# Hybrid decoder layer on eight cores: bias of near score tiles and the far triangle by VectorE instead of TensorE

### Which function is being tuned?

```python
def reference(x, ...):            # x: (8, 4096, 1024) float32, one layer
    x = x + 0.5 * swiglu(rms_norm(x, ffn1_norm_g), ffn1_w_gate, ffn1_w_up, ffn1_w_down)   # d_ff 2816
    proj = rms_norm(x, mix_norm_g) @ w_in
    z_a, q, k_c, v_c, k_s, v_s, k_w, v_w, g = jnp.split(proj, SPLIT_OFFSETS, axis=-1)
    y_a = gmlp_mixer(jax.nn.gelu(z_a), ...)      # gating inside chunks of 128 positions
    y_b = nsa_mixer(q, k_c, v_c, ...)            # 8 heads x 64, 2 groups of keys and values
    x = x + jnp.concatenate([y_a, y_b], axis=-1) @ w_out
    x = x + 0.5 * swiglu(rms_norm(x, ffn2_norm_g), ffn2_w_gate, ffn2_w_up, ffn2_w_down)
    return rms_norm(x, final_norm_g)

# nsa_mixer, for a chunk of 128 queries t: three branches, gated and summed
s_c = q @ kc.T * SCALE + rb[t5_bucket(t - cmp_end)]      # compressed blocks of keys
s_s = q @ kb.T * SCALE + rb[t5_bucket(t - s)]            # 16 selected blocks of 64 keys, s <= t
s_w = q @ kwb.T * SCALE + rb[t5_bucket(t - s)]           # window: 0 <= t - s < 512
o = gb[0] * softmax(s_c) @ vc + gb[1] * softmax(s_s) @ vb + gb[2] * softmax(s_w) @ vwb
```

### Which lines change?

The bias matmuls go. For a tile of the own chunk or the one before, VectorE adds the table to the scores as they leave PSUM (`tb`), into one of two float32 buffers in SBUF (the space of `vnb`), and ScalarE takes the exponentials from there two tiles later. The tables are turned once at the start by four matmuls (`flip`). For the window's farthest tile VectorE multiplies the exponentials by a triangle of ones and zeros (`tw`). `pv` of such tiles comes five tiles later instead of three; the order of tiles within a branch is changed, and block 0 gives one bank of the scores to the branch sums.

```diff
@@ -99,7 +99,7 @@
     j = np.arange(128)[None, :]
-    c["c_tw4"] = np.where(p > j, 0.0, -8.0 * BIG).astype(np.float32)
+    c["c_tw4"] = np.where(p > j, 1.0, 0.0).astype(np.float32)
     n = np.arange(256)[:, None]
@@ -228,11 +228,12 @@
 def win_tiles(c):
-    return [kt for kt in range(c - 4, c + 1) if kt >= 0]
+    return [kt for kt in (c - 1, c - 3, c, c - 4, c - 2) if kt >= 0]
 def sel_tiles(c):
-    return [kt for kt in (c - 1, c) if kt >= 0] + list(range(0, c - 1))
+    rest = list(range(0, c - 1))
+    return [kt for kt in rest[0:1] + [c - 1] + rest[1:2] + [c] + rest[2:] if kt >= 0]
@@ -348,7 +349,11 @@
         G[104 + 24 * i][1].append(("tabl", i // 2, i % 2))
-    G[224][1].extend([("tabs",), ("qf", 0)])
+    G[224][1].append(("tabs",))
+    for g in range(2):
+        G[228 + 4 * g][1].extend([("flip", g, ti) for ti in range(2)])
+        G[230 + 4 * g][1].extend([("flipped", g, ti) for ti in range(2)])
+    G[236][1].append(("qf", 0))
     return G
@@ -404,8 +409,15 @@
-    def __init__(self, c, g, kind, keys, first, last):
-        self.c, self.g, self.kind, self.keys, self.first, self.last = c, g, kind, keys, first, last
+    def __init__(self, c, g, kind, keys):
+        self.c, self.g, self.kind, self.keys = c, g, kind, keys
+        self.first = self.last = False
+    def near(self):
+        return self.kind != "c" and self.c - self.keys < 2
+    def far(self):
+        return self.kind == "w" and self.c - self.keys == 4
@@ -422,6 +434,9 @@
     lag = []
+    held = []
+    weighed = {}
+    banks = 2 if b else 3
     units = [(4 * b + i // 2, i % 2) for i in range(8)]
@@ -435,13 +450,33 @@
+    def held_back():
+        while held:
+            G[-1][1].append(("ex", held.pop(0)))
+    def finish(old):
+        for due in sorted(lag):
+            if due in lag and (TILES[due[1]].c, TILES[due[1]].g, TILES[due[1]].kind) == old:
+                lag.remove(due)
+                weigh(due[1])
...
         u = (tile.c, tile.g)
-        if tile.first:
-            opened.append(({"c": "oce", "w": "wtmp", "s": "stmp"}[tile.kind],) + u)
-            if len(opened) > 2:
-                settle(opened[-3])
+        if t in held:
+            held_back()
+        if u + (tile.kind,) not in weighed:
+            weighed[u + (tile.kind,)] = 0
+            tile.first = True
+            opened.append(u + (tile.kind,))
+            if tile.kind == "c":
+                finish((tile.c - 1, tile.g, "s"))
+            if len(opened) > banks:
+                old = opened[-1 - banks]
+                finish(old)
+                settle(({"c": "oce", "w": "wtmp", "s": "stmp"}[old[2]],) + old[0:2])
+        weighed[u + (tile.kind,)] += 1
+        tile.last = weighed[u + (tile.kind,)] == len({"c": cmp_tiles, "w": win_tiles, "s": sel_tiles}[tile.kind](tile.c))
         G.append((0.4, [("pv", t)]))
@@ -453,27 +488,39 @@
                 G[-1][1].extend(turned_after(waiting.pop(0)))
-        if len(lag) == 3:
-            weigh(lag.pop(0))
-        G[-1][1].append(("ex", t))
-        lag.append(t)
+        if TILES[t].near():
+            G[-1][1].append(("tb", t))
+        for due in sorted(lag):
+            if due[0] <= t and due in lag:
+                lag.remove(due)
+                weigh(due[1])
+        if TILES[t].near():
+            held.append(t)
+        else:
+            G[-1][1].append(("ex", t))
+            if TILES[t].far():
+                G[-1][1].append(("tw", t))
+        while held and held[0] <= t - 2:
+            G[-1][1].append(("ex", held.pop(0)))
+        lag.append((t + (5 if TILES[t].far() or TILES[t].near() else 3), t))
...
         cmps, wins = cmp_tiles(c), win_tiles(c)
-        return ([(c, g, "c", nt, i == 0, i == len(cmps) - 1) for i, nt in enumerate(cmps)]
-                + [(c, g, "w", kt, i == 0, i == len(wins) - 1) for i, kt in enumerate(wins)])
+        return [(c, g, "c", nt) for nt in cmps] + [(c, g, "w", kt) for kt in wins]
...
         sels = sel_tiles(c)
-        return [(c, g, "s", kt, i == 0, i == len(sels) - 1) for i, kt in enumerate(sels)]
+        return [(c, g, "s", kt) for kt in sels]
...
             return
-        while any((TILES[t].c, TILES[t].g, TILES[t].kind) == (*u, "c") for t in lag):
-            weigh(lag.pop(0))
+        for due in sorted(lag):
+            if due in lag and (TILES[due[1]].c, TILES[due[1]].g, TILES[due[1]].kind) == (*u, "c"):
+                lag.remove(due)
+                weigh(due[1])
         settle(("ns",) + u)
@@ -495,8 +542,10 @@
             tile(*what)
-    while lag:
-        weigh(lag.pop(0))
+    for due in sorted(lag):
+        if due in lag:
+            lag.remove(due)
+            weigh(due[1])
     settle()
@@ -599,7 +648,7 @@
                 A = rest
-            L += [("beside", "attention")] + last_turn(b, merged(A, attention_groups(b), 0.95)) + [("beside", "projection")]
+            L += [("beside", "attention", b)] + last_turn(b, merged(A, attention_groups(b), 0.95)) + [("beside", "projection")]
         L += between(b)
@@ -608,6 +657,8 @@
             A = spread_tokens(ffn_groups(FFN_IN_X[7]), 7)
+            A[73][1].remove(("act", FFN_IN_X[7], 8))
+            A[72][1].append(("act", FFN_IN_X[7], 8))
             rest = A[72:242] + [(0, [("dr", FFN_IN_X[7], 5)])]
@@ -621,7 +672,10 @@
 TILE_AT = {t: i for i, t in enumerate(TILE_ORDER)}
-LAST_OF = {(t.c, t.g, t.kind): i for i, t in enumerate(TILES) if t.last}
+LAST_OF = {(t.c, t.g, t.kind): i for i, t in enumerate(TILES)}
+NEAR = [i for i, t in enumerate(TILES) if t.near()]
+NEAR_AT = {t: i for i, t in enumerate(NEAR)}
+NEAR_BEFORE = dict(zip(NEAR[2:], NEAR))
@@ -698,7 +752,7 @@
     for _i, _w in enumerate(_later):
-        COPY_AT[_beside[2 * _i]] = _w
+        COPY_AT[_beside[9 * _i // 5]] = _w
 assert all(w in COPY_AT.values() for w in CAST if copied(w))
@@ -725,7 +779,8 @@
     th = [sb("th%d" % i, [128, 512], F32) for i in range(3)]
-    vnb = [sb("vnb%d" % i, [128, 512], BF16) for i in range(4)]
+    VN = sb("VN", [128, 4 * 512], BF16)
+    vnb = [VN[:, 512 * i:512 * i + 512] for i in range(4)]
     PT = [sb("PT%d" % i, [128, 512], BF16) for i in range(6)]
@@ -847,20 +902,10 @@
-    def bias_tables(tile):
-        g = tile.g
-        if tile.kind == "c":
-            return []
-        if tile.keys == tile.c:
-            return [(turned[:, :], TD[:, g, :, :])]
-        if tile.keys == tile.c - 1:
-            return [(turned[:, :], TS1[:, g, :, 0:112])]
-        if tile.kind == "w" and tile.keys == tile.c - 4:
-            return [(ident[:, :], TW4[:, :].unsqueeze(1).to_broadcast([128, 4, 128]))]
-        return []
+    def biased(t):
+        i = NEAR_AT[t] % 2
+        return VN[:, 1024 * i:1024 * i + 1024].bitcast(F32)
@@ -880,11 +925,14 @@
-        def beside(what):
+        def beside(what, b=None):
+            rings["S"], rings["O"] = ([2, 3, 4], [6, 7, 5]) if b == 0 else ([2, 3, 4, 5], [6, 7])
+            turn["O"] = 0
             rings["A"] = [0, 1] if what == "attention" else [1, 2, 0]
...
             turn["M"] = 0
+            turn["S"] = 1
@@ -903,6 +951,13 @@
+        def flip(g, ti):
+            claim(("flip", g, ti), 6 + ti, "tabs", g, ti, "turned")
+            q.wait_ge(*S["tabs"].at(g, ti))
+            q.wait_ge(*S["cpl"].all())
+            pe.matmul(psb[6 + ti][:, :], lhsT=turned[:, :], rhs=(TD, TS1)[ti][:, g, :, :].rearrange("p h q -> p (h q)"),
+                      start=True, stop=True).then_inc(*S["tabmm"].up(g, ti))
@@ -1065,7 +1120,7 @@
             b, ci, g = tile.c // 4, tile.c % 4, tile.g
-            claim(("sc", t), "S", "ex", t)
+            claim(("sc", t), "S", "tb" if tile.near() else "ex", t)
             bank = psb[bank_of["sc", t]]
@@ -1087,11 +1142,7 @@
                     lhsT = KW[g][:, 128 * kw:128 * kw + 128]
-            tabs = bias_tables(tile)
-            mm = pe.matmul(bank[:, :], lhsT=lhsT, rhs=rhs, start=True, stop=not tabs)
-            for ti, (rows, table) in enumerate(tabs):
-                mm = pe.matmul(bank[:, :].rearrange("p (h q) -> p h q", h=4)[:, :, 0:table.shape[2]], lhsT=rows, rhs=table, start=False, stop=ti == len(tabs) - 1)
-            mm.then_inc(*S["sc"].up(t))
+            pe.matmul(bank[:, :], lhsT=lhsT, rhs=rhs, start=True, stop=True).then_inc(*S["sc"].up(t))
@@ -1113,7 +1164,7 @@
             bank = psb[bank_of[use]]
-            q.wait_ge(*S["ex"].at(t))
+            q.wait_ge(*S["tw" if tile.far() else "ex"].at(t))
             for h in range(4):
@@ -1274,6 +1325,7 @@
                 q.wait_ge(*S["gmm"].at(b - 1, ci))
+                q.wait_ge(*S["ex"].at(max(t for t in NEAR if TILES[t].c == 4 * b - 1)))
             act.activation(out=vnb[ci][:], in_=vge[ci], func=AF.Square, accum_out=vsum[:, ci:ci + 1]).then_inc(*S["vss"].up(b, ci))
@@ -1321,6 +1373,10 @@
         def ex(t):
+            if TILES[t].near():
+                q.wait_ge(*S["tb"].at(t))
+                act.activation(out=PT[t % 6][:, :], in_=biased(t), func=AF.Exp, scale=0.125).then_inc(*S["ex"].up(t))
```

(24 more changed lines are left out.)

### What does the profiler show before the change?

How to read it: one execution, slowest core, us unless ns; L and a number is a source line. 1 busy time by engine, 2 the same in 40 slices (tenths; PEclk the granted TensorE clock), 3 DMA queues, 4 the chain that set the end, 5 groups by cost and what they waited for, 6 DMA issues and landing times.

```text
span 2944.6 us, 58310 instructions; the slowest of 8 cores (2916.9 to 2944.6 us)
## 1 busy us (share of the span) xinstructions
PE 2842.8 (97%) x18982; PEld 1397.5 (47%) x18982; DVE 1422.3 (48%) x3018; ACT 1520.2 (52%) x2793; POOL 293.7 (10%) x531
## 2 busy tenths in 40 slices
PE   6999999998999999999999999999999999999997
PEld 2344444453445544455445554455544555445543
DVE  4334644544446564644645445454364543543253
ACT  3125542454236652466426764277742688569831
POOL 4332323112110100001000010000100000000000
PEclk9999999999999999999999999999999999999999
DMA  9999989877686755435453354532455323432254
GB/s 170 179 183 194 191 164 167 187 156 209 143 179 151 164 165 175 130 95 173 147 159 101 88 184 126 169 93 83 158 152 159 96 79 106 149 97 60 70 173 126
DMA packets 217932, 423.54 MB, mean 144 GB/s; under 512 B 28771, under 2 KB 49123, under 8 KB 215692
## 3 DMA queue, kind: packets, MB, share of 16 engines
q1 hardware_dynamic: 159468, 286.86, 33.4%
q0 software_dynamic: 56208, 130.71, 23.6%
q10 hardware_dynamic: 1968, 2.25, 0.5%
HBM read 464.86 MB, written 60.36 MB: 178 GB/s over the span
## 4 chain that ended last, share of the span: by engine, by line
PE 85%; DMA 9%; DVE 3%; issue 2%; ACT 1%; POOL 0%; SPq 0%; DVEq 0%; ACTq 0%; POOLq 0%
PE psb L960 19%; PE psb L936 18%; PE psb L947 18%; PE psb L1091 10%; PE psb L1118 6%; PE psb L1144 3%; PE psb L974 3%; PE psb L1093 2%; PE psb L990 2%; DMA scr_wu<-W 1%; DMA W<-wfm 1%; DMA W<-scr_w 1%; PE psb L998 1%; DMA W<-scr_wg 1%; DMA W<-wo 1%
## 5 line engine op out<-in xcount | busy, mean ns | idle before, releaser
L1325 ACT ACTIVATE PT<-psb 128x512 bf16<-128x512 f32 x1452 | 818.8, 601 | 383.2 <-PE psb L1091 291.7
L936 PE MATMUL psb<-hF,W 128*128 128x512 bf16 x2640 | 705.7, 379 | 5.4 <-DMA W<-scr_wg 2.3
L947 PE MATMUL psb<-hF,W 128*128 128x512 bf16 x2640 | 705.7, 381 | 2.6 <-DVE th L1447 1.9
L960 PE MATMUL psb<-actT,W 128*128 128x512 bf16 x2640 | 651.6, 379 | 3.1 <-DMA W<-wd 2.7
L1447 DVE SCALAR_TENSOR_TENSOR th<-th,psb 128x512 f32<-128x512 f32 x352 | 241.8, 687 | 562.7 <-ACT th L1227 562.3
L1227 ACT ACTIVATE th<-psb 128x512 f32<-128x512 f32 x352 | 210.0, 597 | 568.1 <-PE psb L936 561.8
L1091 PE MATMUL psb<-QS,KS 128*128 128x512 bf16 x1056 | 395.3, 380 | 0.0
L1118 PEld LDWEIGHTS psb<-Vs,PT 128*128 128x128 bf16 x4224 | 263.5, 98 | 231.1 <-issue 4.6
L947 PEld LDWEIGHTS psb<-hF,W 128*128 128x128 bf16 x2640 | 242.1, 98 | 240.0 <-issue 7.0
L960 PEld LDWEIGHTS psb<-actT,W 128*128 128x128 bf16 x2640 | 238.9, 98 | 236.6 <-issue 5.1
L936 PEld LDWEIGHTS psb<-hF,W 128*128 128x128 bf16 x2640 | 238.6, 98 | 233.0 <-issue 9.3
(11 more groups left out here) (191 smaller groups left out, 2599.0 us busy)
## 6 DMA issues: line engine op xcount, KB each, us to landing
W<-scr_wg SPq DMA_DIRECT2D x282, 256.0 KB, 2.9
W<-scr_wu SPq DMA_DIRECT2D x282, 256.0 KB, 3.0
W<-scr_wd SPq DMA_DIRECT2D x200, 256.0 KB, 3.1
W<-scr_wd SPq DMA_DIRECT2D x100, 192.0 KB, 2.9
W<-scr_wfm SPq DMA_DIRECT2D x72, 256.0 KB, 5.3
W<-wd POOLq DMA_DIRECT2D x56, 256.0 KB, 8.9
W<-scr_w SPq DMA_DIRECT2D x56, 256.0 KB, 5.4
outT<-xb POOLq DMA_DIRECT2D x56, 256.0 KB, 3.9
```

Of the source, the lines that this page charges most:

```text
L936: mm = pe.matmul(psb[bank_of["gate", n, f]][:, :], lhsT=wt[:, k, :], rhs=norm_source(ni)[:, k, :], start=k == 0, stop=k == 7)
L947: mm = pe.matmul(psb[bank_of["up", n, f]][:, :], lhsT=wt[:, k, :], rhs=norm_source(ni)[:, k, :], start=k == 0, stop=k == 7)
L960: mm = pe.matmul(psb[bank_of["dn", n, d]][:, :], lhsT=wt[:, f - 8 * s, :], rhs=acts(n, f), start=f == 0, stop=f == NF - 1)
L1325: act.activation(out=PT[t % 6][:, :], in_=psb[bank_of["sc", t]][:, :], func=AF.Exp, scale=0.125).then_inc(*S["ex"].up(t))
```

### What were the times without the change?

| | |
|---|---|
| time, median of 3 runs | 2951.68 us (fastest 2950.58) |
| profiled execution: its own time / span of its slowest core | 2946.27 us / 2944.6 us |
| TensorE (PE) busy | 2842.8 us, 97% of the span |
| VectorE (DVE) / ScalarE (ACT) busy | 1422.3 us, 48% / 1520.2 us, 52% |
| L1093, the bias matmuls | 128 with `TD`, 379 ns each; 124 with `TS1`, 353 ns; 56 with `TW4`, 380 ns |
| L1325, exponentials (ACT) | 1452 of 601 ns, 818.8 us |
| VectorE, 128x512 float32 with an operand from PSUM (L1447) | 687 ns |
| longest waits of TensorE in sum: norm of the first block (L912) / output weights (L1144) | 21.2 us / 10.8 us |

### What did the forecast say?

The prediction took TensorE to bound the kernel, with 85% of the chain that ended last. It summed 2951.7 - 62 (bias matmuls gone) + 10 (handed back) = 2900 us, 8 times in 10 between 2885 and 2925.

### What happened to the run time?

Slower: a run takes 0.95% more time than it did.

| | before | after |
|---|---|---|
| median of 5 runs | 2950.74 us | 2982.86 us |
| ratio | | 1.0095, 95% interval 1.0078 to 1.0112 |
| span of core 4 in the profiled execution | 2944.6 us | 2967.1 us |

The change makes the kernel 0.95% slower, some 28 us. The forecast was 2900 us, range 2885 to 2925. In some executions, of whatever kernel, one die shows a lower granted clock (0.92 against 0.99 in one of the changed kernel) and the time is some per cent longer; the medians take these in (three of six executions of the reordered kernel further down), while all ratios here are of the undisturbed executions alone. The profile's page is of core 0 (span 2984.3 us), whose trace lacks some 2% of the matmul records; all further rows of the changed kernel are of core 4, as before, whose trace is complete. First the page: shares of the chain that ended last, where TensorE had 85% before.

The account below looks back on a forecast made before the run.

Parts of the forecast that it names:

- the 308 bias matmuls hold it for 62 us: On TensorE: 184 x 0.22 + 124 x 0.18 = 63 us, less 0.9 us for four flips, saved: 2.1%.
- A faster TensorE meets the weight transfers sooner: Early blocks, DMA engines busy 0.90 of 400 to 700 us: some gain lost, within a 10 us allowance.
- VectorE's new work takes up to 212 us: On VectorE: 252 additions of some 0.69 us and 56 far-triangle multiplies, at most 212 us on 1422 us.
- That lies off the path that sets the end: VectorE's added work, 56% of the span in all, costs nothing while scores, branch sums and gate sums keep slack.
- 10 us are handed back: Allowance against the 62 us gain, for earlier-met transfers and later release of gate and up banks together.
- gate banks let go late: An addition before a gate product delays releasing one of two gate and up banks; shares the 10 us allowance.
- The strongest way to the other side: Dense last blocks: TensorE waits at nearly every biased tile, 252 waits of 0.5 us, 126 us, making 3015 us.
- The chance of 0.04: Whole kernel: the forecast's chance that the change makes it slower by over 2%.

Follow-up runs that it names:

- the reordered kernel: The changed kernel's tile order, lags and third sum bank, with bias and triangle matmuls back on TensorE, no additions or multiplies: ratio 0.9948 to the kernel before.

### Why was the prediction wrong?

The measured time was 0.95% above before; 1.7% below was forecast (2900 us). **The main cause of the loss is that the additions and multiplies on VectorE, 197 us of work, are bound into its in-order program between the products and branch sums that TensorE waits for: with the new order of tiles in place but no bias work on any engine the kernel took 0.9774 of before, with this work on VectorE 1.0095, so it costs some 95 us where the matmuls it replaces cost 51 to 53 us.** TensorE's waits for VectorE on core 4 were 26 us in sum in the former kernel and 89 in the latter.

Point by point:

- *TensorE bounds the kernel, and the 308 bias matmuls hold it for 62 us.* Held. The usual spacings of all matmuls (from one start to the next, the 10th percentile for each number of columns) fell by 61.8 us in sum on core 4, and leaving the bias out altogether in the old order made the kernel 53 us faster (0.982, interval 0.9801 to 0.9839).
- *A faster TensorE meets the weight transfers sooner, and they take some of it back.* Not borne out. TensorE's waits for transfers on core 4 were 36 us before, 34 with the bias left out in the old order, and 29 in the changed kernel. The 9 us that are missing there from the 62 are little more than the interval of that ratio, 6 us either way, and nothing shows what they are.
- *VectorE's new work takes up to 212 us.* Held: 252 additions of 688 ns and 56 multiplies of 423 ns took 197 us. For the addition, the Trainium skill, "VectorE: DVE Perf Modes", the section on the TRN2 errata, gives (N + 151) / 0.96 ns for a float32 tensor_tensor, 691 ns at N = 512, and this trace agrees with its 688 ns.
- *That lies off the path that sets the end as long as scores, branch sums and gate sums keep their slack; 10 us are handed back, for transfers and for gate banks let go late.* **This is the step that failed.** The slack was not there. The late gate banks were named rightly, but the term for them was a guess, and branch sums and score banks had none. That the work lies off the path was argued from VectorE's busy share, 38 of 100 us in a dense stretch, and the share is an average with no order in it. VectorE takes its steps in order. An addition can't start before its scores and a multiply not before its exponentials, and all behind them stand too: in one place VectorE idled 1.77 us before a multiply and began a gate product 2.8 us after its tanh was there. The waits of TensorE for gate and up products grew on core 4 from 5 to 27 us, those for VectorE's readings of the window's and the selected tiles' sums (`vtmp`, `stp`) from 5 to over 25, and all gaps, the spacing of matmuls above the usual one, by 85 us, not 10. With the additions cut to 222 ns and the multiplies to 191, but all waits kept, 48 of the 95 us remained; with full operations that waited for nothing and that nobody waited for, 25 us.
- *The strongest way to the other side: additions wait behind VectorE's normalizing steps, exponentials behind the additions, and TensorE waits at nearly every biased tile in the dense last blocks, 3015 us.* The engine was the right one to fear and the path was another: what TensorE waited for was mostly not the biased tiles but VectorE's other results. The chance of 0.04, of a loss above 2%, was for that extreme only, and no case between it and 10 us was priced. The direct wait of value matmuls for a near tile's exponentials, with value matmuls five tiles later, was 3.1 us in sum on core 4, and that of score matmuls for banks that an addition lets go 9.2 us; in the old order with lags of three tiles the former was 33.6 us, and that kernel took 3007.9 us. And the loss was not in the last blocks alone: on core 4 the gaps grew by 9 to 18 us in every block but one, and there a wait of 9.1 us for output weights had gone.
- *Left out of the sum: the new order of tiles.* With the bias matmuls left on TensorE, the new order with its lags, third bank and places of the weight copies gave 0.9948, some 15 us faster. That hid a part of the loss, and the additions themselves cost less in the new order, 95 us against 112 in the old. Without this luck the kernel was slower still, 1.0199 of before.

What stays open: the near additions and the far multiplies were never put back one without the other, so their shares of the 95 us are not known; on core 4 the multiply follows its exponential with nothing between, and VectorE idles 27.6 us before 56 of them, against 163 us before 252 additions. Nor is it shown which of the tile order, the lags, the third bank and the places of the weight copies makes the 15 us, nor what the exponentials that come two tiles later and the PSUM banks held until the addition have in the 95.

### What carries over to other kernels?

Work moved off the bounding engine onto one that is half idle is not free: ask where in the helper's in-order program it stands, what it must wait for there, and which results behind it the bounding engine needs within a microsecond or two. Price it by that slack, not by the busy share; here 197 us of VectorE work cost 95 us, and the matmuls it replaced, 62 us by their spacing, cost 51 to 53. A change made of a move and a reordering should be timed in both halves: here the reordering alone, with the matmuls left where they were, was the faster kernel, by 0.5%.

### What did the runs show of the hardware?

A wait of TensorE of less than some 0.16 us leaves no idle time in the profile, since each is drawn 0.38 us long and the next starts after 0.215; the spacing of starts showed 85 us of new gaps on core 4 where idle time (span less busy time) grew from 101.8 to 162.1, by 60 us. VectorE's addition of 128x64 elements from PSUM took 222 ns against 688 for 128x512: the eighth part costs a third. With both operands in SBUF the 128x512 addition took 683 to 704 ns, so it was no shorter for that. ScalarE's exponential took 627 ns from the float32 buffer in SBUF and 601 ns from PSUM.
